# Last feed-forward slab: down tiles set between gate/up tiles, and a last group cut in two

## What was changed

In the last slab of each layer every down tile now stands behind a gate/up tile of the next group, from the second gate/up tile on; only the last group's four down tiles follow at the end. In the last layer the last group is cut into two halves of 256 tokens, and only two down tiles follow. For the last four tiles of the output the norm's first pass writes into a free weight buffer instead of `X`, so that it doesn't wait for the square, and the second pass and the store are made in halves of 512 columns. Beside that, two users of the accumulation buffers get a class of their own, with a limit of 4, and of the first norm 6 tiles instead of 8 are done at once, and the other 10 instead of 8 are caught up in the first slab.

```diff
-        S.pool("PS", [ps(f"P{b}", [128, 512]) for b in range(8)], {"A": 6, "F": 4, "T": 2})
+        S.pool("PS", [ps(f"P{b}", [128, 512]) for b in range(8)], {"A": 6, "G": 4, "F": 4, "T": 2})
...
-        def layer_norm(i, mv, cell=()):
+        def layer_norm(i, mv, cell=(), store=None):
...
+            else:
+                y = S.vt("W")
+                S.add("dve", lambda e: e.scalar_tensor_tensor(out=y.handle[:].bitcast(F32), in0=X[:, i, :], scalar=s(2), in1=GBUF[:], op0=ALU.add, op1=ALU.mult),
+                      reads=[(mv, 2), mv, ("X", i, 0), ("X", i, 1), "GBUF"], writes=[y], dur=1.29)
...
+            for h in range(2):
+                c = slice(h * 512, (h + 1) * 512)
+                S.add("dve", lambda e, c=c: e.scalar_tensor_tensor(out=X[:, i, c], in0=y.handle[:].bitcast(F32)[:, c], scalar=s(5), in1=BBUF[:, c], op0=ALU.mult, op1=ALU.add),
+                      reads=[y, "BBUF", (mv, 5), mv, ("Xq", i)], writes=[("X", i, h)], dur=0.69)
+                store(h, c)
...
-                o = S.vt("PS", "A")
+                o = S.vt("PS", "G" if c[0] == "gb" else "A")
...
-                m = S.vt("PS", "A")
+                m = S.vt("PS", "G")
...
-        def gate_up(w, ml, n):
+        def gate_up(w, ml, n, part=None):
...
+            lo, ln = (n * 512, 512) if part is None else (n * 512 + 256 * part, 256)
...
-                        r = e.matmul(o.handle[:], lhsT=wv[:, h, k, :], rhs=XT[:, k, n * 512:(n + 1) * 512], start=(k == 0), stop=(k == 7))
+                        r = e.matmul(o.handle[:, 0:ln], lhsT=wv[:, h, k, :], rhs=XT[:, k, lo:lo + ln], start=(k == 0), stop=(k == 7))
...
-                if si != 1:
+                if si == 0:
                     for n in range(NG):
                         for ml in range(nm):
                             gate_up(ws[ml], ml, n)
-                            if si == 0 and n < 2 and ml % 2:
-                                catch_up([("BIG", ml - 1, 4 * n)])
-                        if last and n > 0:
-                            for t in range(4):
-                                down(wd, nm, 4 * n - 4 + t, si, after)
+                            if (n * nm + ml) % 2 == 0:
+                                catch_up([("BIG", ml, 4 * n)])
+                if last:
+                    parts = [[(n, None)] for n in range(NG)] if nxt is not None else [[(0, None)], [(1, None)], [(2, None)], [(3, 0)], [(3, 1)]]
+                    tail = []
+                    for part in parts:
+                        (n, h), = part
+                        lag, tail = tail, list(range(4 * n, 4 * n + 4)) if h is None else [4 * n + 2 * h, 4 * n + 2 * h + 1]
+                        for ml in range(nm):
+                            gate_up(ws[ml], ml, n, h)
+                            if ml and lag:
+                                down(wd, nm, lag.pop(0), si, after)
+                    rest = tail
...
-                for i in range(12 if last else 0, NT):
+                for i in rest if last else range(NT):
                     down(wd, nm, i, si, after)
...
-                if i < 8:
+                if i < 6:
                     layer_norm(i, mv)
                     cast_transpose(i)
...
+                elif i >= 12:
+                    layer_norm(i, mv, store=lambda h, c: outs.append(
+                        S.add("sp", lambda e: e.dma_start(out=out_d[i * 128:(i + 1) * 128, c], in_=X[:, i, c]), reads=[("X", i, h)], dma=True, dur=0.5, nbytes=262144)))
```

More of the change, by code:

```diff
@@ L473, in layer_norm @@
                   reads=[(mv, 2), mv, ("X", i, 0), ("X", i, 1)], writes=[(mv, 3), xb, ("Xq", i)], dur=1.36)
-            S.add("dve", lambda e: e.scalar_tensor_tensor(out=X[:, i, :], in0=X[:, i, :], scalar=s(2), in1=GBUF[:], op0=ALU.add, op1=ALU.mult),
-                  reads=[(mv, 2), mv, ("X", i, 0), ("X", i, 1), "GBUF", ("Xq", i)], writes=[("X", i), ("X", i, 0), ("X", i, 1)], dur=1.29)
+            if store is None:
+                S.add("dve", lambda e: e.scalar_tensor_tensor(out=X[:, i, :], in0=X[:, i, :], scalar=s(2), in1=GBUF[:], op0=ALU.add, op1=ALU.mult),
+                      reads=[(mv, 2), mv, ("X", i, 0), ("X", i, 1), "GBUF", ("Xq", i)], writes=[("X", i), ("X", i, 0), ("X", i, 1)], dur=1.29)
+            else:
+                y = S.vt("W")
+                S.add("dve", lambda e: e.scalar_tensor_tensor(out=y.handle[:].bitcast(F32), in0=X[:, i, :], scalar=s(2), in1=GBUF[:], op0=ALU.add, op1=ALU.mult),
+                      reads=[(mv, 2), mv, ("X", i, 0), ("X", i, 1), "GBUF"], writes=[y], dur=1.29)
             S.add("dve", lambda e: e.tensor_scalar(out=s(4), in0=s(3), scalar1=1.0 / D, scalar2=EPS, op0=ALU.mult, op1=ALU.add),
@@ L478, in layer_norm @@
             S.add("pool", lambda e: e.tensor_tensor(out=s(5), in0=s(4), in1=CNH[:, 0:1], op=ALU.pow), reads=[(mv, 4), mv, "CNH"], writes=[(mv, 5)], dur=0.6)
-            S.add("dve", lambda e: e.scalar_tensor_tensor(out=X[:, i, :], in0=X[:, i, :], scalar=s(5), in1=BBUF[:], op0=ALU.mult, op1=ALU.add),
-                  reads=[("X", i), "BBUF", (mv, 5), mv], writes=[("X", i), ("X", i, 0), ("X", i, 1)], dur=1.29)
+            if store is None:
+                S.add("dve", lambda e: e.scalar_tensor_tensor(out=X[:, i, :], in0=X[:, i, :], scalar=s(5), in1=BBUF[:], op0=ALU.mult, op1=ALU.add),
+                      reads=[("X", i), "BBUF", (mv, 5), mv], writes=[("X", i), ("X", i, 0), ("X", i, 1)], dur=1.29)
+                return
+            for h in range(2):
[3 more added lines that the diff above has]
+                store(h, c)
         def residual(i, nh, pv, alpha, mv=None):
@@ L664, in project @@
                 after(i, mv)
-        def gate_up(w, ml, n):
+        def gate_up(w, ml, n, part=None):
             pg, pu = S.vt("PS", "F"), S.vt("PS", "F")
             t = S.vt("T", "F")
+            lo, ln = (n * 512, 512) if part is None else (n * 512 + 256 * part, 256)
+            cells = range(lo // 128, (lo + ln) // 128)
             for h, o in ((0, pg), (1, pu)):
@@ L672, in mm @@
                     for k in range(8):
-                        r = e.matmul(o.handle[:], lhsT=wv[:, h, k, :], rhs=XT[:, k, n * 512:(n + 1) * 512], start=(k == 0), stop=(k == 7))
+                        r = e.matmul(o.handle[:, 0:ln], lhsT=wv[:, h, k, :], rhs=XT[:, k, lo:lo + ln], start=(k == 0), stop=(k == 7))
                     return r
[L676 to L679, removed]
+                S.add("pe", mm, reads=[w] + [("XT", c) for c in cells], writes=[o], dur=8 * mm_us(ln), hold=[t] if h == 0 else ())
+            S.add("act", lambda e: e.activation(out=t.handle[:, 0:ln], in_=pg.handle[:, 0:ln], func=AF.Silu), reads=[pg], writes=[t], dur=0.6, table="silu")
+            S.add("dve", lambda e: e.tensor_tensor(out=BIG[:, ml, lo:lo + ln], in0=pu.handle[:, 0:ln], in1=t.handle[:, 0:ln], op=ALU.mult),
+                  reads=[pu, t], writes=[("BIG", ml, c) for c in cells], dur=0.69)
         def down(wd, nm, i, si, after):
@@ L774, in after2 @@
                 S.shift = 150 * (i // 4) if more and i >= 8 else 0
-                layer_norm(i, mv)
                 if more:
+                    layer_norm(i, mv)
                     cast_transpose(i)
                     S.shift = 0
+                elif i >= 12:
+                    layer_norm(i, mv, store=lambda h, c: outs.append(
+                        S.add("sp", lambda e: e.dma_start(out=out_d[i * 128:(i + 1) * 128, c], in_=X[:, i, c]), reads=[("X", i, h)], dma=True, dur=0.5, nbytes=262144)))
                 else:
+                    layer_norm(i, mv)
                     outs.append(S.add("sp", lambda e: e.dma_start(out=out_d[i * 128:(i + 1) * 128, :], in_=X[:, i, :]), reads=[("X", i)], dma=True, dur=0.5, nbytes=524288))
```

## What the kernel has to compute

```python
def _norm_stats(x, eps=LN_EPS):
    mu = jnp.mean(xf, axis=-1, keepdims=True)
    var = jnp.mean(jnp.square(xf - mu), axis=-1, keepdims=True)
    return ((xf - mu) * lax.rsqrt(var + eps)).astype(x.dtype)
...
def swiglu(h, w_gate_up, w_down):
    gu = h @ w_gate_up                       # D_MODEL 1024 -> 2 * D_FF, D_FF = 2816
    g, u = gu[..., :D_FF], gu[..., D_FF:]
    return (jax.nn.silu(g) * u) @ w_down
...
    for l in range(DEPTH):                   # DEPTH 4
        proj = x @ w_in[l]
        ...
        mix = jnp.concatenate([ya, yb, yc], axis=-1) @ w_o[l]
        h = layer_norm(ALPHA * x + mix, ln1_g[l], ln1_b[l])
        x = layer_norm(ALPHA * h + swiglu(h, w_gate_up[l], w_down[l]), ln2_g[l], ln2_b[l])
```

## The kernel as it stood

| | |
|---|---|
| time, median of 3 runs | 2626.9 us (2626.42 to 2627.59) |
| the profiled execution's own time | 2631.07 us |
| its span, slowest of 8 cores | 2629.5 us (cores 2619.5 to 2629.5) |
| TensorE (PE) busy | 2547.4 us, 97%; 90% of the chain that ended last |
| VectorE (DVE) busy | 1328.5 us, 51% |
| ScalarE (ACT) busy | 745.0 us, 28% |
| GpSimd (POOL) busy | 400.4 us, 15% |
| weight load of 128 x 128 (PEld), mean | 98 ns |
| gate/up matmuls of 512 columns | 5517 recorded beside 5632 weight loads, 1212.8 us busy |

### Profiler output for the unedited kernel

How to read it: one execution, slowest core, us unless ns; L and a number is a source line. 1 busy time by engine, 2 the same in 40 slices (tenths; PEclk the granted TensorE clock), 3 DMA queues, 4 the chain that set the end, 5 groups by cost and what they waited for, 6 DMA issues and landing times.

```text
span 2629.5 us, 36557 instructions; the slowest of 8 cores (2619.5 to 2629.5 us)
## 1 busy us (share of the span) xinstructions
PE 2547.4 (97%) x12080; PEld 1175.1 (45%) x12320; DVE 1328.5 (51%) x2441; ACT 745.0 (28%) x1273; POOL 400.4 (15%) x673
## 2 busy tenths in 40 slices
PE   6999999999999999999999999999999999999996
PEld 3444444444444444444444444444444444444443
DVE  5775332226887523133687752313468774322347
ACT  5533201013553410101365341010235433011022
POOL 4410000001441000000144100000014310000001
PEclk9999999999999999999999999999999999999998
DMA  7633423124364342212446343320354542332212
GB/s 175 134 65 69 76 32 68 25 46 70 60 106 73 61 84 51 40 17 50 79 70 103 54 81 65 59 34 15 59 83 77 97 77 45 64 57 34 37 42 96
DMA packets 161783, 173.02 MB, mean 66 GB/s; under 512 B 125120, under 2 KB 127296, under 8 KB 161600
## 3 DMA queue, kind: packets, MB, share of 16 engines
q0 software_dynamic: 32960, 113.39, 25.8%
q1 hardware_dynamic: 128640, 57.28, 10.4%
HBM read 246.27 MB, written 8.39 MB: 97 GB/s over the span
## 4 chain that ended last, share of the span: by engine, by line
PE 90%; issue 3%; DVE 2%; DMA 2%; POOL 2%; ACT 1%; DVEq 0%; POOLq 0%; ACTq 0%; SPq 0%
PE P L673 45%; PE P L689 23%; PE P L502 11%; PE P L659 8%; PE P L517 2%; DMA XT<-XB 1%; POOL SM L532 1%; DMA W<-w_chunks 0%; ACT VN L545 0%; PE P L558 0%; POOL T L612 0%; DMA X<-x 0%; DMA W<-w_v 0%; POOL SM L531 0%; DVE X L474 0%
## 5 line engine op out<-in xcount | busy, mean ns | idle before, releaser
L673 PE MATMUL P<-XT,W 128*128 128x512 bf16 x5517 | 1212.8, 379 | 6.1
L673 PEld LDWEIGHTS P<-XT,W 128*128 128x128 bf16 x5632 | 551.0, 98 | 664.6
L678 DVE TENSOR_TENSOR BIG<-P,T 128x512 bf16<-128x512 f32 x352 | 242.8, 690 | 766.9 <-PE P L673 708.3
L677 ACT ACTIVATE T<-P 128x512 f32<-128x512 f32 x352 | 209.5, 595 | 1247.7 <-PE P L673 1247.6
L689 PE MATMUL P<-W,BIG 128*128 128x512 bf16 x2257 | 515.9, 379 | 2.5
L485 DVE SCALAR_TENSOR_TENSOR X<-X,P 128x512 f32<-128x512 f32 x512 | 347.9, 686 | 334.4 <-PE P L689 292.9
L502 PE MATMUL P<-XT,W 128*128 128x512 bf16 x1745 | 406.8, 385 | 26.9 <-DVE T L625 14.6
L689 PEld LDWEIGHTS P<-W,BIG 128*128 128x128 bf16 x2304 | 225.4, 98 | 271.9
L502 PEld LDWEIGHTS P<-XT,W 128*128 128x128 bf16 x1792 | 174.4, 99 | 236.0 <-issue 40.9
L659 PE MATMUL P<-W,BIG 128*128 128x512 bf16 x1003 | 222.4, 379 | 1.2 <-ACT T L573 0.2
L478 POOL TENSOR_TENSOR MVB<-MVB,CNH 128x1 f32<-128x1 f32 x128 | 85.9, 671 | 761.8 <-DVE MVB L476 460.4
(11 more groups left out here) (65 smaller groups left out, 1096.6 us busy)
## 6 DMA issues: line engine op xcount, KB each, us to landing
W<-w_gu_t POOLq DMA_DIRECT2D x88, 512.0 KB, 6.3
W<-w_chunks POOLq DMA_DIRECT2D x56, 512.0 KB, 7.0
W<-w_dn_t POOLq DMA_DIRECT2D x36, 512.0 KB, 5.6
X<-x SPq DMA_DIRECT2D x16, 512.0 KB, 7.8
W<-w_o_t POOLq DMA_DIRECT2D x16, 512.0 KB, 6.4
out<-X SPq DMA_DIRECT2D x16, 512.0 KB, 2.6
W<-w_v POOLq DMA_DIRECT2D x16, 384.0 KB, 8.3
GBUF<-ln_g SPq DMA_DIRECT2D x8, 512.0 KB, 5.9
```

The source lines that it names most:

```text
L673: r = e.matmul(o.handle[:], lhsT=wv[:, h, k, :], rhs=XT[:, k, n * 512:(n + 1) * 512], start=(k == 0), stop=(k == 7))
L677: S.add("act", lambda e: e.activation(out=t.handle[:, 0:512], in_=pg.handle[:], func=AF.Silu), reads=[pg], writes=[t], dur=0.6, table="silu")
L678: S.add("dve", lambda e: e.tensor_tensor(out=BIG[:, ml, n * 512:(n + 1) * 512], in0=pu.handle[:], in1=t.handle[:, 0:512], op=ALU.mult), re ...
```

## Forecast, written ahead of the run

TensorE, busy for 97% of the span, was taken to bound the kernel; 11 us net at the end and 6 us at the starts of layers 1 to 3, nothing elsewhere, gave 2610 us, range 2600 to 2618.

## On the chip

About level: a run takes 0.32% less time than it did.

The changed kernel takes 2619.9 us against 2627.5 us before (medians of 8 runs of each in alternation). Left out of the ratio are three of these 16 runs, of 2937 to 3069 us; in the two of them after the change the cores of one die show a lower granted clock. The ratio of the others is 0.9968, with a 95% interval of 0.9958 to 0.9978: about 8.4 us faster. 17 us were forecast, with 2600 to 2618 us as the range. The profiled execution took 2617.64 us, with a span of 2616.0 us on its slowest core.

What follows compares the result with a forecast made beforehand.

Steps and rivals of the forecast that it cites:

- The end: After the last matmul, VectorE's backlog from eight down tiles in a row fills 20.5 us; shrinking it gains 11 us net.
- The count of 8.5 to 9 us from the last matmul to the end: After the last matmul: residuals, norm steps, two half passes until 4.8 us, then under 4.0 us more, instead of 20.5 us.
- The cost ahead of the last matmul: In the last layer: TensorE waits about 0.6 us for the last gate/up product; 192 half matmuls cost perhaps 0.3 us more.
- The way to a slower kernel: Last layer's half matmuls: weight loads not hidden behind 256 columns, 192 times 98 ns, 19 us more, 2635 us; slower 0.03.
- The layer boundaries: Start of layers 1 to 3: norming tiles 8 to 11 earlier shortens TensorE's waits; 6 us counted, at most 17.
- No effect of the buffer classes and the moved catch-up: New tile limits and moved catch-up act where TensorE hardly waits, so they change nothing.

## Review

### Why the direction was right and the size was not

The main cause of the gain is the end of the program. Behind the last matmul stood 20.6 us in which VectorE worked off the residuals and norms of the last tiles; after the change 10.1 us stand there (medians of 8 cores), and the last feed-forward part is 1.3 us longer: 9.2 us net. With the new slab in the last layer alone, and the rest of the kernel as before, the same two stretches give 9.4 us, and the time was 2617.5 us against 2626.8 us.

**The end: right in mechanism, near in size.** The prediction said that a backlog of VectorE sets the end, because eight down tiles in a row take TensorE 2.6 us each and VectorE about 4.3 us, and counted 11 us net; 9.2 were measured. The runs bear the backlog out: behind the last matmul VectorE has two residual halves and two tiles' passes left instead of five halves and nine passes, and with four instead of two tiles behind the last gate/up tile 12.6 us followed the last matmul instead of 10.1.

The count of 8.5 to 9 us from the last matmul to the end was too small. It followed the last tile alone, while VectorE still had the tile before it in its queue. The last tile's second residual ended 2.3 us after the last matmul (1.1 forecast for it and the mean), behind the earlier tile's first pass of 1.28 us. Its pow ended after 6.2 us (3.5 forecast), behind the earlier tile's two half passes of 1.41 us. The last half pass ended after 7.7 us (4.8 forecast). A quicker store gave part of it back: 2.4 us from the last half pass to the end of the span, where the whole store before had 4.0 us.

**The cost ahead of the last matmul: 1.3 us, forecast 0.9.** TensorE waited 0.9 us for the last gate/up product (0.6 forecast), as the waits of core 1 show:

```profile
PE P L703 <- DVE BIG L692: 0.9, 1, 0.9
```

On two of the eight cores, the slowest among them, the first of the four matmuls behind this wait is missing in the records; the row there shows 1.07 us and names ScalarE. That leaves 0.4 us of the 1.3 for the halves of 256 columns (0.3 forecast).

**The way to a slower kernel: refuted.** The matmuls of 256 columns could have waited for their weight loads, at 98 ns each. If so, the kernel would have become slower, with 2635 us. In the changed kernel's timeline a row of 56 such matmuls takes 6.28 us, in which the last one's own duration is counted whole:

```profile
2582.14 6.28 PE L687 MATMUL P<-XT,W 128*128 128x256 bf16 x56
```

From start to start they are 109 ns apart, against 216 for the gate/up matmuls of 512 columns in the same trace, so the loads stay hidden. The Trainium skill ("TensorE: Matmul & The Clock Gate", section "Back-to-back issue gap") gives the spacing of single matmuls as columns / 2.4 + 2.5 ns; by it 109 and 216 ns, and this trace agrees. The 131 ns that the same section gives for a sustained stream of 512 columns is not seen here.

**The layer boundaries: this step failed.** The prediction counted 6 us, of at most 17, there. It said that TensorE's wait of 4.7 us for a pooled tile comes from VectorE still norming tiles 8 to 15 of the layer before, and that doing tiles 8 to 11 earlier shortens it. Measured was nothing: the stretch with all three boundaries took 1928.2 us before and after. Three things were wrong.

First, VectorE's norm passes do not make the wait. With the norm passes of tiles 8 to 15 cut to 64 of 1024 columns, and the order kept, the wait went from 4.6 to 4.3 us. VectorE is then busy without a break on the mixers' own statistics, pooling and gating for more than 15 us up to the end of the wait. That was to be seen before: a wait that names VectorE says who came last, not which of its work was to blame, and the rows of VectorE just ahead of the wait were the mixers'. All of those passes taken away were worth 4.1 us over three boundaries.

Second, the passes did not leave the boundary. In the kernel before, three of them start on core 7 in the 31 us from layer 0's last down tile to the end of the long wait (1.8, 3.0 and 12.4 us after that tile); after the change, three start in the same stretch (3.1, 6.7 and 10.8 us).

Third, the wait of 4.6 us did go, but not the standing still. The new order waits six times, for 0.6 to 2.3 us, on VectorE, ScalarE, GpSimd and one load: 7.0 us in place of 5.6 on one core. In the changed kernel, too, short norm passes left the idle time where it was, at 6.9, 6.8 and 6.5 us. Which links of the mixers' chain set it, and whether another order would remove it, stays open.

**No effect of the buffer classes and the moved catch-up: not borne out for the classes.** The prediction put both at nothing, because they act where TensorE hardly waits. With the classes alone the idle time stayed at 5.1 to 6.3 us a boundary, but layers 1 to 3 took 2.9 us longer, 1931.1 us against 1928.2. In the whole change, which takes 1928.2 us there, this cost doesn't show; what makes up for it was not separated. The projection and the feed-forward part of these layers have no idle time of TensorE before or after. They are longer by 2.4 and 2.6 us after the change only because matmuls of the mixers stand in them, the latter 16 of the next layer's among the last down tiles, and the mixers' stretch is 5 us shorter. The catch-up was not tried by itself.

### What to carry to other kernels

At the end of a program, count the work of the slower engine for every tile that still follows the last work of the faster one. Space those tiles out among work that needs the slower engine less, and make the last group small; here that, with the free buffer and the half stores, halved 20.6 us. Inside the program, before a wait is put down to a backlog, look at which instructions the named engine ran just ahead of it: take the suspected work away while keeping the order, and see whether the wait moves.

### What the hardware showed that was not expected

A wait of TensorE cost more than itself. Behind the wait of 4.6 us in the kernel before, 16 matmuls of 512 columns take 6.27 us; another row of 16, at 729.50 us, takes 3.62 us. The timeline of the kernel before, core 7:

```profile
705.13 6.27 PE L502 MATMUL P<-XT,W 128*128 128x512 bf16 x16 [4.56 <-DVE T L625]
```

The busy times by stretch (busy us of each engine, granted clock, DMA share, GB/s) show the clock, before:

```profile
700.00:712.00 12.00, 7.44 (x30) 2.84 (x29) 10.32 (x19) 7.42 (x16) 3.69 (x8) 0.72 0.22 40
```

and after, in the same stretch, where the longest wait is 2.3 us:

```profile
700.00:712.00 12.00, 10.41 (x52) 5.04 (x53) 11.88 (x20) 6.33 (x14) 4.04 (x7) 1.00 0.17 23
```

The mean of 0.72 is made of the two levels, 1.2 and 2.4 GHz, the lower one granted after TensorE had stood still. Over layers 1 to 3 the clock withheld, which is the stretch times one minus the granted share and counts time in which TensorE stood still too, falls from 6.8 to 1.7 us, while the idle time of the three boundaries grows from 17.3 to 20.5 us (medians of 8 cores). The two work against each other, and the changed kernel, with 1 us more idle time a boundary, is no slower there. The clock does not differ everywhere: between layers 2 and 3 (1980 to 2000 us) both kernels show 0.91 on this core.

A pow of 128 x 1 on GpSimd took 0.55 us alone and 1.53 us where a first norm pass had started 0.16 us ahead of it. In the timeline of the kernel before:

```profile
2616.97 1.28 DVE L474 SCALAR_TENSOR_TENSOR X<-X,MVB,GBUF 128x1024 f32<-128x1024 f32 x1
2617.13 1.53 POOL L478 TENSOR_TENSOR MVB<-MVB,CNH 128x1 f32<-128x1 f32 x1 [4.84 <-DVE MVB L476]
...
2623.61 0.55 POOL L478 TENSOR_TENSOR MVB<-MVB,CNH 128x1 f32<-128x1 f32 x1 [2.79 <-DVE MVB L476]
```

The Trainium skill ("GPSIMD Engine Reference", section "Specifications") says that GpSimd shares its SBUF interfaces with VectorE and contends with VectorE instructions that have two SBUF inputs; these rows agree, since that pass reads two.
